# Norm means by one f32 product, roots by logarithm and exponential, sample convolution on TensorE, and resident conv weights for tile 0 in a conv and pooling decoder step on 8 cores

**Trace summary.** How to read it: one execution, slowest core, us unless ns; L and a number is a source line. 1 busy time by engine, 2 the same in 40 slices (tenths; PEclk the granted TensorE clock), 3 DMA queues, 4 the chain that set the end, 5 groups by cost and what they waited for, 6 DMA issues and landing times.

```text
span 1172.0 us, 18891 instructions; the slowest of 8 cores (1161.5 to 1172.0 us)
## 1 busy us (share of the span) xinstructions
PE 1066.9 (91%) x6850; PEld 509.1 (43%) x6850; DVE 531.6 (45%) x826; ACT 465.7 (40%) x788; POOL 442.2 (38%) x387
## 2 busy tenths in 40 slices
PE   0586857899999999999999999999999999969995
PEld 0343434345455555444444444444444444424442
DVE  0559987455970233345961325258902342420012
ACT  2245423326455323426356224253563242146410
POOL 5328962253255026453263127441540171410011
PEclk9988887899999999999999999999999999979997
DMA  9999699797689999997866977858866545314411
GB/s 178 155 167 197 122 177 185 218 199 164 140 138 173 179 172 215 265 247 178 203 149 134 211 202 232 264 180 167 230 159 181 190 169 215 147 63 153 144 72 72
DMA packets 40778, 205.17 MB, mean 175 GB/s; under 512 B 4032, under 2 KB 4544, under 8 KB 26688
## 3 DMA queue, kind: packets, MB, share of 16 engines
q0 software_dynamic: 20304, 76.68, 41.0%
q1 hardware_dynamic: 20384, 127.28, 32.4%
HBM read 237.71 MB, written 45.34 MB: 242 GB/s over the span
## 4 chain that ended last, share of the span: by engine, by line
PE 84%; DVE 8%; DMA 4%; issue 2%; POOL 1%; ACT 0%; DVEq 0%; POOLq 0%; ACTq 0%
PE ps L632 20%; PE ps L654 19%; PE ps L541 8%; PE ps L412 5%; PE ps L566 5%; PE ps L589 5%; PE ps L484 5%; PE ps L489 5%; PE ps L610 4%; PE ps L521 4%; DMA cwr_sb<-cwr 3%; PE ps L470 1%; DVE pooled L946 1%; DVE xT L971 1%; DVE cfs L972 1%
## 5 line engine op out<-in xcount | busy, mean ns | idle before, releaser
L632 PE MATMUL ps<-s_t,ring 128*128 128x512 bf16 x1024 | 234.8, 383 | 2.8 <-ACT s_t L1309 1.9
L654 PE MATMUL ps<-r2f,ring 128*128 128x512 bf16 x1024 | 223.3, 379 | 0.0
L1626 POOL TENSOR_TENSOR accN<-accN,tqn 128x512 f32<-128x512 f32 x84 | 107.2, 1276 | 273.1 <-ACT tqn L1292 269.6
L632 PEld LDWEIGHTS ps<-s_t,ring 128*128 128x128 bf16 x1024 | 97.3, 99 | 127.5 <-issue 20.6
L654 PEld LDWEIGHTS ps<-r2f,ring 128*128 128x128 bf16 x1024 | 99.6, 98 | 119.9 <-issue 1.7
L1602 POOL DMA_DIRECT2D ring<-wblk x72 | 53.1, 739 | 246.6 <-PE ps L654 72.2
L1292 ACT ACTIVATE tqn<-xT 128x512 f32<-128x512 f32 x84 | 52.3, 627 | 196.2 <-DVE xT L1123 151.1
L1123 DVE SCALAR_TENSOR_TENSOR xT<-ps,modT,xT 128x512 f32<-128x512 f32 x32 | 24.0, 750 | 232.9 <-PE ps L654 232.9
L541 PE MATMUL ps<-h,ring 128*128 128x512 bf16 x512 | 116.7, 386 | 5.3 <-DMA ring<-wblk 5.2
L1460 ACT ACTIVATE ps<-ps 128x512 f32<-128x512 f32 x128 | 74.5, 582 | 106.4 <-PE ps L632 106.4
L946 DVE COPY pooled<-aext 32x1040 bf16<-32x1040 bf16 x120 | 96.4, 804 | 1.7
(11 more groups left out here) (172 smaller groups left out, 1319.8 us busy)
## 6 DMA issues: line engine op xcount, KB each, us to landing
ring<-wblk POOLq DMA_DIRECT2D x72, 1024.0 KB, 13.2
ring<-wscr SPq DMA_DIRECT2D x68, 1024.0 KB, 6.6
wscr<-ring SPq DMA_DIRECT2D x32, 1024.0 KB, 10.2
xT<-xin SPq DMA_DIRECT2D x8, 1024.0 KB, 9.8
yo<-xT SPq DMA_DIRECT2D x12, 512.0 KB, 5.4
yo<-xT SPq DMA_DIRECT2D x8, 256.0 KB, 2.2
ncs_old<-sconv SPq DMA_DIRECT2D x1, 1664.0 KB, 17.7
xT<-shist POOLq DMA_DIRECT2D x4, 272.0 KB, 25.3
```

The lines of the kernel that those rows point to most:

```text
L632: m = pe.matmul(psum[b][:, 0:NT], lhsT=wcol(slot, k, jj), rhs=s_t[:, k, :], start=k == 0, stop=k == 7)
L654: m = pe.matmul(psum[b][:, 0:NT], lhsT=slot[:, k * 128:(k + 1) * 128], rhs=r2f[:, k * 512:(k + 1) * 512], start=k == 0, stop=k == 31)
L1626: pool.tensor_tensor(out=accN[:, :], in0=accN[:, :], in1=tq[i % 2][:, :], op=ALU.add).then_inc(s["pool_acc"], 1)
```

**Starting point.**

| what | value |
|---|---|
| median of 3 runs | 1197.9 us (1172.58, 1197.9, 1302.76) |
| profiled execution | 1173.59 us, span of its slowest core 1172.0 us |
| spans of the 8 cores | 1161.5 to 1172.0 us |
| granted TensorE clock, mean of a core | 0.963 to 0.970 |
| PE busy | 1066.9 us (91%), 6850 matmuls |
| DVE, ACT, POOL busy | 531.6, 465.7, 442.2 us |
| DMA | 205.17 MB, 175 GB/s |

**Computes.**

```python
h = (_rms(x) * (1.0 + sc1) + sh1)
a_val, a_gate, u, ga, gb = split(h @ w_in)
a = a_val * sigmoid(a_gate)
a_ext = concatenate([conv_hist, a], axis=1)          # 30 rows of history
cf = depthwise_conv(a_ext, conv_w) + conv_b           # width 31
mu = mean(cf); var = mean(square(cf - mu))
cn = (cf - mu) * rsqrt(var + EPS) * ln_g + ln_b
o_a = silu(cn) @ w_conv_out
pooled = trailing means (2, 4, 8, 16) of u, minus u   # 15 rows of history
o_b = (pool_mix(pooled) * pool_scale) @ w_pool_out
m = sigmoid(ga) * o_a + sigmoid(gb) * o_b
x = x + g1 * (m @ w_out)
h2 = (_rms(x) * (1.0 + sc2) + sh2)
x = x + g2 * (square(relu(h2 @ w_ff1)) @ w_ff2)
y = _rms(x) * final_g
```

**Patch.**

- Means (`norm_mean`, `snorm_mean`, `ln_mean`, `sln_mean`): one f32 product with a 128x128 matrix of 1/D gives the mean on every partition. The products of one column, the diagonal matrices `dgA` and `dgB` and the reciprocals go.
- Roots: `exp(-0.5 * ln(x + EPS))` by two ScalarE activations in PSUM, over 512 columns (64 for the sample). The LayerNorm is now a subtraction, then a multiplication, per chunk.
- The sample's conv: its history is laid out by the host as `sst`, windows of 11 rows for each group of 32 partitions, so that 256 products of 64 columns (32x128 weights) on TensorE do it, in `hook_U0` at j of 4 to 7. `s_window` is 16 small copies.
- Conv weights of tile 0: eight sets stay in `r2f`, built in pairs at the start, one pair ahead of each of the first four modulation blocks. GpSimd issues the load of `cwr` first of all.
- Hooks of the norms move by one or two steps in stages A, U, G, CO.

```diff
-            def norm_sum(kind, t):
+            def norm_mean(kind, t):
                 n = NORMN[kind, t]
-                b = take(("sum", kind, t))
+                b = take(("norm", kind, t), hold=True)
                 q.wait_ge("dve_const", 1)
                 q.wait_ge("pool_acc", 7 * n)
-                for c in range(4):
-                    m = pe.matmul(psum[b][:, c:c + 1], lhsT=accN[:, c * 128:(c + 1) * 128], rhs=oned[:, 0:1], start=True, stop=True)
-                m.then_inc(s["pe_norm_sum"], 1)
-                give(b, "act_sd", n)
-            def norm_bc(kind, t):
-                n = NORMN[kind, t]
-                b = take(("bc", kind, t), hold=True)
-                q.wait_ge("dve_diag", n)
-                pe.matmul(psum[b][:, 0:NT], lhsT=ones[:, :], rhs=dgA[:].rearrange("p q n -> p (q n)"), start=True, stop=True).then_inc(s["pe_norm_bc"], 1)
+                pe.matmul(psum[b][:, 0:NT], lhsT=oned[:, :], rhs=accN[:, :], start=True, stop=True).then_inc(s["pe_norm"], 1)
                 return b
...
+            def s_conv(j):
+                if j == 0:
+                    take(("sconv",), hold=True)
+                b = bank_at["sconv",]
+                q.wait_ge("pool_wq", j + 1)
+                q.wait_ge("dve_saes", j // 2 + 1)
+                for g in range(8):
+                    for c in range(4):
+                        m = pe.matmul(psum[b][32 * c:32 * c + 32, j * NW:(j + 1) * NW].rearrange("p (n t) -> p n t", t=LS), lhsT=cwt(0, j)[:, 4 * g + c, :],
+                                      rhs=sst[:, j, c, :, g:g + LS], start=g == 0, stop=g == 7)
+                m.then_inc(s["pe_sconv"], 1)
+                if j == 7:
+                    give(b, "dve_scf", 1)
...
+            def ln_mean(t):
+                b1 = take(("ln1", t), hold=True)
+                b2 = take(("ln2", t), hold=True)
                 q.wait_ge("pool_cacc", 7 * (t + 1))
-                for acc, c0 in ((acc1, 0), (acc2, 4)):
-                    for c in range(4):
-                        m = pe.matmul(psum[b][:, c0 + c:c0 + c + 1], lhsT=acc[:, c * 128:(c + 1) * 128], rhs=oned[:, 0:1], start=True, stop=True)
...
+                pe.matmul(psum[b1][:, 0:NT], lhsT=oned[:, :], rhs=acc1[:, :], start=True, stop=True)
+                pe.matmul(psum[b2][:, 0:NT], lhsT=oned[:, :], rhs=acc2[:, :], start=True, stop=True).then_inc(s["pe_ln"], 1)
                 return b1, b2
...
-            def norm_sd(kind, t):
-                m = NORMN[kind, t]
+            def rsqrt(ap):
+                step(act.activation(out=ap, in_=ap, func=AF.Ln, bias=epst[:, 0:1], scale=1.0))
+                return act.activation(out=ap, in_=ap, func=AF.Exp, scale=-0.5)
+
+            def norm_rs(kind, t):
                 q.wait_ge("dve_const", 1)
-                q.wait_ge("pe_norm_sum", m)
-                act.activation(out=stn[:, 0, :], in_=psum[bank_at["sum", kind, t]][:, 0:4], func=AF.Sqrt, bias=epst[:, 0:1], scale=1.0).then_inc(s["act_sd"], 1)
+                q.wait_ge("pe_norm", NORMN[kind, t])
+                rsqrt(psum[bank_at["norm", kind, t]][:, 0:NT]).then_inc(s["act_rs"], 1)
...
-            def s_conv(u):
-                hf, tt = divmod(u, 4)
-                cc = slice(4 * hf, 4 * hf + 4)
-                o = sct.rearrange("p (c n k) -> p c n k", n=NS, k=HC)
-                q.wait_ge("in_cw", 16)
-                q.wait_ge("dve_saes", 2 * hf + 2)
-                step(dve.tensor_tensor(out=o, in0=aes[:, cc, :, tt:tt + HC], in1=cw[:, cc, 0:HC].unsqueeze(2).to_broadcast([128, 4, NS, HC]), op=ALU.mult))
-                step(dve.tensor_reduce(out=v4(cfs[:])[:, cc, :, tt], in_=o, op=ALU.add, axis=AX.X))
...
-            step(pool.memset(ident[:], 0.0))
-            pool.affine_select(out=ident[:], in_=ident[:], pattern=[[-1, 128]], compare_op=ALU.not_equal, fill=1.0, base=0,
-                               channel_multiplier=1).then_inc(s["pool_ident"], 1)
-            fetch(4)
             pool.dma_start(out=flat(cwr[:]), in_=cwr_in).then_inc(s["in_cwr"], 16)
             fetch(RING)
...
-            for u in range(3):
-                weights_build(u)
-            ada(SC1, 0)
-            ada(SC1, 1)
-            ada(SH1, 0)
-            ada(SH1, 1)
+            for u, (v, half) in enumerate(((SC1, 0), (SC1, 1), (SH1, 0), (SH1, 1))):
+                weights_build(2 * u)
+                weights_build(2 * u + 1)
+                ada(v, half)
```

More of the change, by code:

```diff
@@ L33 @@
 UW = NT + HP
-AWS = HC + LS
+SW = 7 + LS
 USZ = [2 * NS * ((2 << g) - 1 + LS) for g in range(4)]
@@ L107 @@
 OUT_AT = {s: c for c, s in enumerate([("F1", 2), ("F1", 3), ("F1", 6), ("F1", 8), ("F1", 14), ("F1", 15), ("F1", 20), ("F1", 21)])}
-LN_SUM_AT, LN_BC_AT = ("F1", 28), ("F2", 1)
-LN_AT = {("F2", 3 + 3 * c): c for c in range(NCH)}
+LN_MEAN_AT, LN_RS_AT = ("F1", 30), ("F2", 0)
+LN_AT = {("F2", 2 + 3 * c): c for c in range(NCH)}
 def block_plan():
@@ L271, in build_nc, with cwt @@
         flat = lambda a: a.rearrange("p c n -> p (c n)")
+        def cwt(t, j):
+            return r2f[:, j * 1024:(j + 1) * 1024].rearrange("p (g m) -> p g m", m=32) if t == 0 else wq[(8 * t + j) % 3][:, :, :]
         def rep(t, p):
@@ L369, in mod_half, with snorm_mean @@
                 give(b, "dve_mod", n)
-            def norm_sum(kind, t):
+            def norm_mean(kind, t):
                 n = NORMN[kind, t]
-                b = take(("sum", kind, t))
+                b = take(("norm", kind, t), hold=True)
                 q.wait_ge("dve_const", 1)
                 q.wait_ge("pool_acc", 7 * n)
-                for c in range(4):
-                    m = pe.matmul(psum[b][:, c:c + 1], lhsT=accN[:, c * 128:(c + 1) * 128], rhs=oned[:, 0:1], start=True, stop=True)
-                m.then_inc(s["pe_norm_sum"], 1)
-                give(b, "act_sd", n)
-            def norm_bc(kind, t):
-                n = NORMN[kind, t]
-                b = take(("bc", kind, t), hold=True)
-                q.wait_ge("dve_diag", n)
-                pe.matmul(psum[b][:, 0:NT], lhsT=ones[:, :], rhs=dgA[:].rearrange("p q n -> p (q n)"), start=True, stop=True).then_inc(s["pe_norm_bc"], 1)
-                return b
-            def snorm_sum(n):
-                b = take(("ssum", n))
+                pe.matmul(psum[b][:, 0:NT], lhsT=oned[:, :], rhs=accN[:, :], start=True, stop=True).then_inc(s["pe_norm"], 1)
+                return b
+            def snorm_mean(n):
+                b = take(("snorm", n))
+                q.wait_ge("dve_const", 1)
                 q.wait_ge("act_ssq", n)
                 for c in range(NCH):
[L392 to L399, removed]
+                    m = pe.matmul(psum[b][:, 0:NW], lhsT=oned[:, :], rhs=ssq[:, c * NW:(c + 1) * NW], start=c == 0, stop=c == 7)
+                m.then_inc(s["pe_snorm"], 1)
                 give(b, *(("dve_sy", 1) if n == 3 else ("dve_shs", n)))
@@ L411, in conv_pe @@
                     for c in range(4):
-                        m = pe.matmul(psum[b][32 * c:32 * c + 32, 0:NT], lhsT=wq[u % 3][:, 4 * g + c, :], rhs=rep(t, j // 2)[:, j % 2, c, g:g + NT], start=g == 0, stop=g == 7)
+                        m = pe.matmul(psum[b][32 * c:32 * c + 32, 0:NT], lhsT=cwt(t, j)[:, 4 * g + c, :], rhs=rep(t, j // 2)[:, j % 2, c, g:g + NT], start=g == 0, stop=g == 7)
                 m.then_inc(s["pe_conv"], 1)
                 give(b, *cf_done(t, j))
-            def ln_sum(t):
-                b = take(("ln", t))
-                q.wait_ge("pool_cacc", 7 * (t + 1))
-                for acc, c0 in ((acc1, 0), (acc2, 4)):
-                    for c in range(4):
-                        m = pe.matmul(psum[b][:, c0 + c:c0 + c + 1], lhsT=acc[:, c * 128:(c + 1) * 128], rhs=oned[:, 0:1], start=True, stop=True)
-                m.then_inc(s["pe_ln_sum"], 1)
-                give(b, "dve_ldiag1", t + 1)
@@ L436, in ln_end, with sln_mean @@
-                give(banks[1], "dve_ladd", 8 * t + 8)
-            def sln_sum():
-                b = take(("sln",))
+                give(banks[0], "dve_lsub", 8 * t + 8)
+                give(banks[1], "dve_lmul", 8 * t + 8)
+            def sln_mean():
+                b = take(("sln",), hold=True)
                 q.wait_ge("dve_scf", 1)
@@ L442, in sln_sum @@
                 for c in range(NCH):
-                    pe.matmul(psum[b][0:NW, 0:1], lhsT=cfs[:, c, :], rhs=oned[:, 0:1], start=c == 0, stop=c == 7)
+                    pe.matmul(psum[b][:, 0:NW], lhsT=oned[:, :], rhs=cfs[:, c, :], start=c == 0, stop=c == 7)
                 for c in range(NCH):
[L445 to L454, removed]
+                    m = pe.matmul(psum[b][:, NW:2 * NW], lhsT=oned[:, :], rhs=ts[:, c * NW:(c + 1) * NW], start=c == 0, stop=c == 7)
+                m.then_inc(s["pe_sln"], 1)
             def merge_step(m, src, c0):
@@ L507, in conv_slot @@
                     conv_pe(t, MULT_AT[stage, i])
[L508 to L511, removed]
+                if (stage, i) == LN_MEAN_AT:
+                    lb[t] = ln_mean(t)
```

(123 more changed lines are left out.)

211 lines of the change are left out of this document (72 added, 139 removed).

**Effect.** Faster: a run takes 2.6% less time than it did.

| | before | changed |
|---|---|---|
| median | 1185.24 us (4 runs, 1171.94 to 1302.76) | 1141.39 us (4 runs, 1139.22 to 1143.0) |
| compared runs | 1171.94, 1172.58 us | all four |
| profiled execution, slowest span | 1173.59, 1172.0 us | 1139.94, 1138.4 us |
| PE busy, matmuls | 1066.9 us, 6850 | 1037.2 us, 6814 |
| DVE busy | 531.6 us | 478.9 us |

The median of before holds two disturbed executions that the comparison leaves out. The ratio of the changed kernel to the one before is 0.9736 (95% interval 0.970 to 0.9771), about 31 us less. The forecast was 1138 us, in a range of 1116 to 1164.

What follows compares the result with a forecast made beforehand. TensorE, 9 tenths busy over most of the span, was taken to set the pace. Tile 0's 18, its own work's 15 and the tail's 3 us sum to 36 off 1172.6 us; forecast 1138 us, range 1116 to 1164.

Steps and rivals of the forecast that it cites:

- tile 0: First tile: TensorE's waits for copies, weight blocks and LayerNorms shrink, less 6 us given back to DMA; 18 us net.
- TensorE's own work: All tiles: one-column norm products go, 16 and 9 us; the sample's conv adds 256 products, 10 us; net 15 us.
- the tail: Last two norms: one product and two activations replace products, root, reciprocal and diagonal; about 3 us saved together.
- the sample's conv: Tile 0: leaving VectorE's queue takes 12 of 14.7 us off waits for the LayerNorm's diagonal and the sample's LayerNorm.
- The weights: Tile 0: building moved to the start and conv weights loaded first; 7 us off copies, 5 us off stage A's block waits.
- the copies: Tile 0: TensorE's wait for shifted copies, which compete with GpSimd's weight building; 7 of 14.2 us go.
- What was to be given back to DMA: Tile 0: DMA is at 9 tenths, so an earlier TensorE meets blocks not there yet; 6 us given back.
- The rival: Every root: two ScalarE table loads delay gates and squared ReLUs, DMA retakes tile 0's gain; about 1200 us; slower by over 2%: 0.03.

**Why the forecast of the time was right, and which of its terms were not.**

The main cause of the gain is the norm part: means by one f32 product, roots by logarithm and exponential, no diagonals. With it alone, the sample's conv still on VectorE and the conv weights built in turn, the kernel took 0.9801 of the time of before (interval 0.9737 to 0.9865), about 23 of the 31 us by the ratio (16 to 31). With the resident weights added it took 0.9722 (0.967 to 0.9774), and 0.9756 on another chip; with all three 0.9736 and 0.9746. In the traces, as means of eight cores and of two executions where there are two, the span of the kernel before is 1165.7 us, 1149.8 with the norm part, 1140.4 with the weights too, and 1135.9 with everything: 15.9, 9.4 and 4.5 us.

The prediction's sum was 18 us in tile 0, 15 us of TensorE's own work and 3 us in the tail, 36 us in all. Taken off 1172.6 us that gives 1136.6; the 1138 us forecast are not quite its sum. The gain was 31 us by the times and 29.8 in the traces, and the term that was most too large in the total is TensorE's own work. Inside tile 0 it is the sample's conv.

**Where the gain lies.** From the start of stage PO of tile 0 to the end of the span the kernel before takes 953.6 us and six executions of four kernels that have the norm part, with or without the other parts, 940.4 to 941.9 us. A fifth, the changed kernel with two norm products of VectorE moved behind the last merged chunk, takes 944.2. So 12 us outside the first stages belong to the norm part; the other parts act only ahead of that point, where 212.1 us became 208.3, 199.3 and 194.3 (means of two executions for the last two).

**TensorE's own work: the right term, too large.** The prediction took 25 us for one-column products that go and 10 us for those of the sample's conv that come, net 15. Busy time bears the net out: the products of norms took 56.7 us before and 34.3 after, and the sample's conv added 3.5 (it was put at 10, and at 7.5 at least), so 18.9 us less. But busy time is not elapsed time. A stage CO with one norm in it went from 15.5 to 14.7 us, 0.8 and not 1.3, and F2, where the eight products of the LayerNorm were, from 57.0 to 55.3 us, three times. Stage O of tiles 1 and 2 gave 1.3 us back each, as VectorE makes two norm products for the next tile ahead of the last merged chunk; moved behind it, the stage took 14.2 us in place of 15.1, 13.8 before. Behind tile 0's stage G and ahead of the last stage O the norm part saves 8.5 us. Its 3.8 us inside tile 0 (212.1 to 208.3) come on top; how much of them is TensorE's own work and how much VectorE's shorter queue was not parted.

**The tail: right.** It was put at 3 us and gave 3.7: with the norm part alone the last O stage with the norm behind it went from 25.9 to 23.7 us, and the time from the start of the last F2 stage to the end of the span from 72.0 to 70.5. The two activations now stand behind the last product, where the root stood ahead of it, so up to the last product alone the gain would look 2 us larger. The end of the chain, start and length in us, first before, then changed:

```profile
1158.13 1.85 PE ps L377 x8
...
1160.07 0.27 ACT stn L1298
...
1160.71 0.70 DVE dgA L816
...
1161.55 2.06 PE ps L385 x2
```

```profile
1125.38 2.06 PE ps L372 x2
...
1127.52 0.67 ACT ps L1191
1128.27 0.59 ACT ps L1192
1128.96 0.75 DVE xT L825
```

Five steps of 5.6 us (one-column products, root, reciprocal, diagonal, spreading product: 1158.13 to 1163.70) became three of 3.6 us.

**The sample's conv: the step of tile 0 that failed.** The prediction took 12 us for it, since the waits for the LayerNorm's diagonal (9.2 us) and for the sample's LayerNorm (5.5 us) ended on VectorE while the conv filled its queue. Both waits did go away, but they do so with the norm part alone, the conv still on VectorE. Put back on VectorE in the changed kernel, the conv cost 2.2 us on the same chip, which the times can't tell from nothing; in the traces of both chips stage PO began 5.0 us later. Below VectorE's wait there was a second one: the weight blocks. In the kernel before without the history products the wait for the diagonal fell from 9.2 to 2.0 us and the one for blocks in the same stage rose from 5.2 to 13.0. That kernel took 0.9916 of the time of before (0.9875 to 0.9956), about 10 us less, but only 3.1 us at the start of stage PO in its trace. So what the conv costs in the kernel before, with its diagonals, lies between 3 and 10 us and is open; with the norm part in, it is 2 to 5.

**The weights: near.** Put at 12 us, they gave 9.4 in the traces, about 10 in the times. What was told of the copies holds in the main: their 14.2 us wait stood in every kernel that builds the weights in turn and is 0.8 to 2.8 us in those with resident weights. That is 11 to 13 us where 7 were taken, but waits for blocks took back part of it: in stage U they went from 0.1 to 10.1 us with the resident weights, as means of eight cores. GpSimd's busy time in stage A fell from 18.73 to 12.70 us, and VectorE's copies to the buffer `pooled` in tile 0 from 1145 to 653 ns, before (0 to 140.7 us) and changed (0 to 137.2 us):

```profile
L946 DVE COPY pooled<-aext 32x1040 bf16<-32x1040 bf16 x24 | 27.5, 1145 | 0.3
```

```profile
L874 DVE COPY pooled<-aext 32x1040 bf16<-32x1040 bf16 x24 | 15.7, 653 | 0.3
```

The slow copies are those beside GpSimd's arithmetic. In tile 0 of the kernel before, over all eight cores, 242 copies with no such instruction beside them took 0.44 us on average, 0.65 at most, and 134 that had one beside them for over half of their time took 1.66 us. In the changed kernel 307 took 0.44 us and 60 took 1.24. Only 38 of the 134 stood beside a weight build, the others beside GpSimd's sums. No run held GpSimd still, so the cause is read from the coincidence.

**What was to be given back to DMA: the mechanism right, its size hidden.** The prediction gave back 6 us. On the slowest cores waits for weight blocks up to 330 us rose only from 21.1 to 24.2 us from before to changed, as means of eight cores from 19.4 to 26.8, and to 31.0 on the other chip. But with the norm part alone they were 29.8 us, and 40.3 with the resident weights too: nearly all that the other waits lost had turned into waits for blocks. Without the load of the conv's history stage U was 11 us shorter, stage G 10 us longer, and stage PO started at the same 193 us.

That the sum of tile 0 looks exact (18 forecast, 17.8 in the traces) is luck. The weights and the conv, for which 24 less 6 us were taken, brought stage PO forward by 9.0 and 5.0 us, 14 and not 18; the 3.8 us that the norm part gives there, of which the prediction's terms for tile 0 held nothing (its term for TensorE's own work may hold a part), made up the rest.

**The rival did not come about.** The prediction's way to a slower kernel was two table loads of ScalarE for each root, one for the logarithm and one for the exponential. The profile has one load of 1.28 us ahead of the logarithm and none ahead of the exponential. Groups of table loads by line, the norms' roots before (the largest of four lines) and all roots changed:

```profile
L1298 ACT ACT_TABLE_LOAD x11 | 14.1, 1283 | 40.1 <-PE ps L377 40.0
```

```profile
L1191 ACT ACT_TABLE_LOAD x17 | 21.8, 1283 | 41.2 <-PE ps L372 41.1
```

The 20 roots had 17 loads before too (11, 4, 1 and 1 at four lines), and over all lines there are 34 before and 34 after. The Trainium skill, "ScalarE: Activation LUTs", section "Table sets: the hidden batching unit", has logarithm and exponential in one set, so that the pair costs one load; the trace agrees, with 17 loads for the 20 roots and none at the line of the exponential.

**What to carry to other kernels.**

A wait that a row names can be the last of several that end close together: before its length is taken off, look at what else is due at that moment. Where DMA is at 0.9 or more of a stage, take off a compute engine's wait no more than the DMA idle of the stretch (here 16 us of the first 217), unless the bytes or the slots change too. That is a reading of this one kernel, not a rule that a run tested. Short products taken from between long ones where TensorE sets the pace, and steps between engines on the open end of a chain, were the sounder gain: about 12 us in every kernel that had them but one, 9 in that one.

**What the runs showed of the hardware.**

- 256 products of 32 weight columns and 64 moving columns, in four groups of output partitions, took 3.5 us together, 14 ns each in sequence, though one lasts 214 ns; 16 products of 128 weight columns and 64 moving columns took 0.47 us, 29 ns each. The prediction's bound from the latter was twice too high.
- A weight block cast from f32 by GpSimd's queue took longest to land in tile 0, where they follow each other closely: the medians are 13.2 us before and 17.5 us after over the whole span, and 26.1 and 26.3 us in tile 0 (0 to 220 and 0 to 200 us), with one piece of 41 us in the chain of the changed kernel.
- The granted clock of stage G of tile 0 was 0.83 before, where TensorE idled 23.6 of 76.4 us, and 0.94 after, where it idled 9.4 of 55.3 us; each is a mean over the two levels, 1.2 and 2.4 GHz. The sum of idle time does not fix it: with the norm part alone it was 0.78, with 18.7 of 68.6 us idle.
- A VectorE copy of 32x1040 bf16 took 0.44 us by itself and 1.66 us beside an arithmetic instruction of GpSimd, as means over tile 0 of the kernel before.
- The 34 table loads of ScalarE took 1.28 us each, in both kernels. In the changed one, between other activations, a load starts 0.02 us behind the activation ahead of it, and the next activation 0.01 us behind the load.
